# The third expert pair's gate and down weights issued without waiting for the first row gather

### What is the reference?

```python
g_sel = jnp.argmax(softmax(hf @ w_rg + b_rg), axis=-1)          # 1 of 4 groups
pe = softmax(le[rows, g_sel], axis=-1)                          # 8 experts of that group
top_w, top_i = lax.top_k(pe, 2)                                 # 2 of them
...
hid = silu(einsum('nd,edf->nef', hf, w1)) * einsum('nd,edf->nef', hf, w3)
hid = hid * gate[..., None]
y = einsum('nef,efd->nd', hid, w2)
x = x + g2 * y
```

### What was edited?

SyncE no longer waits for `gathered[0]` between the third pair's `w1` and `w3`. Everything else is as it was: `w3` and `w2` of that pair have free slots from the start, so SyncE issues them at once, and the next wait it meets is that for the first pair's `e_up`, ahead of the fourth pair's `w1`.

```diff
@@ load_up(r, p) @@
                 q, after = p % RING, sp.to_reg(PAIRS * r + max(p, 2))
                 for w, name, landed, used in ((0, "w1", w1_in, e_up), (1, "w3", w3_in, e_h)):
-                    if w and p == RING - 1:
-                        sp.wait_ge(gathered[0], 16)
                     sp.wait_ge(small_in, 16)
                     sp.wait_ge(used, after)
```

### What did one profiled run look like?

How to read it: one execution, slowest core, us unless ns; L and a number is a source line. 1 busy time by engine, 2 the same in 40 slices (tenths; PEclk the granted TensorE clock), 3 DMA queues, 4 the chain that set the end, 5 groups by cost and what they waited for, 6 DMA issues and landing times.

```text
span 800.8 us, 13914 instructions
## 1 busy us (share of the span) xinstructions
PE 701.1 (88%) x5337; PEld 562.5 (70%) x5337; DVE 359.8 (45%) x570; ACT 269.7 (34%) x499; POOL 101.3 (13%) x164
## 2 busy tenths in 40 slices
PE   0698999998699999999988999777999989786765
PEld 0297888887599999999978999755555555444431
DVE  1566777766433433444323356642324332332228
ACT  0445655554443445554334542300111110111100
POOL 2013222222000011111110000011121121111320
PEclk9999999999899999999999999978999999999998
DMA  9967588774636795442316347799999999999961
GB/s 315 354 161 233 150 258 242 259 256 139 214 111 189 183 288 159 109 108 82 97 34 195 105 141 287 272 377 358 418 416 417 417 417 419 417 418 417 401 188 65
DMA packets 134024, 201.92 MB, mean 252 GB/s; under 512 B 11641, under 2 KB 115977, under 8 KB 120920
## 3 DMA queue, kind: packets, MB, share of 16 engines
q1 hardware_dynamic: 126040, 188.32, 66.7%
q0 software_dynamic: 6048, 11.08, 4.0%
q10 hardware_dynamic: 1888, 1.86, 0.8%
HBM read 193.80 MB, written 18.12 MB: 265 GB/s over the span
## 4 chain that ended last, share of the span: by engine, by line
PE 43%; SPq 17%; issue 16%; ACT 7%; DVE 6%; DMA 5%; DVEq 2%; ACTq 2%; POOL 2%; POOLq 1%
PE ps L616 20%; SPq L528 10%; PE ps L611 7%; PE ps L612 6%; PE ps L613 6%; SPq L538 5%; DMA e_w<-in_w 4%; ACT w_hi L1218 3%; DVE w_lo L1553 2%; DMA raw<-in_w_in 1%; SPq L437 1%; ACT sig_r L1352 1%; ACT z_na L1399 1%; DVEq L1801 1%; ACTq L1351 1%
## 5 line engine op out<-in xcount | busy, mean ns | idle before, releaser
L616 PE MATMUL ps<-e_w,xgT 128*64 128x256 f32 x1024 | 120.2, 392 | 17.2 <-DMA e_w<-in_w 12.4
L616 PEld LDWEIGHTS ps<-e_w,xgT 128*64 128x64 f32 x1024 | 79.9, 141 | 54.2 <-issue 26.4
L611 PE MATMUL ps<-hT_hi,w_hi 128*128 128x320 f32 x320 | 102.3, 320 | 3.0 <-DVE w_lo L1553 2.8
L1553 DVE TENSOR_TENSOR w_lo<-raw,w_hi 128x2048 fp32r<-128x2048 f32 (+1 forms) x26 | 68.1, 2619 | 76.4 <-ACT w_hi L1218 76.4
L612 PE MATMUL ps<-hT_lo,w_hi 128*128 128x320 f32 x320 | 99.5, 311 | 0.0
L613 PE MATMUL ps<-hT_hi,w_lo 128*128 128x320 f32 x320 | 99.5, 311 | 0.0
L616 PE MATMUL ps<-e_w,hidT 128*64 128x512 f32 x256 | 61.4, 622 | 8.3 <-issue 5.9
L1921 DVE TENSOR_SCALAR h_e<-h_e 128x256 f32<-128x256 f32 x16 | 6.4, 401 | 137.3 <-ACT h_e L1467 137.3
L1218 ACT ACTIVATE w_hi<-raw 128x2048 fp32r<-128x2048 f32 (+1 forms) x26 | 56.4, 2170 | 29.0 <-PE ps L613 25.7
L611 PEld LDWEIGHTS ps<-hT_hi,w_hi 128*128 128x128 f32 x320 | 60.7, 190 | 5.5 <-issue 4.1
L613 PEld LDWEIGHTS ps<-hT_hi,w_lo 128*128 128x128 f32 x320 | 60.8, 190 | 0.0
(11 more groups left out here) (280 smaller groups left out, 1283.6 us busy)
## 6 DMA issues: line engine op xcount, KB each, us to landing
e_w<-in_w SPq DMA_DIRECT2D x94, 1024.0 KB, 24.1
raw<-in_w_in SPq DMA_DIRECT2D x45, 512.0 KB
ada_late<-in_w_ada SPq DMA_DIRECT2D x16, 1024.0 KB, 7.1
ada_first<-in_w_ada SPq DMA_DIRECT2D x8, 1024.0 KB, 21.5
raw<-in_w_in SPq DMA_DIRECT2D x8, 1024.0 KB
raw<-in_w_oa SPq DMA_DIRECT2D x4, 1024.0 KB
raw<-in_w_ob SPq DMA_DIRECT2D x4, 1024.0 KB
raw<-in_w_out SPq DMA_DIRECT2D x4, 1024.0 KB
```

Of the source, the lines that this page charges most:

```text
L611: nc.tensor.matmul(out, lhs_hi, rhs_hi, start=first, stop=False, skip_group_check=True)
L616: return nc.tensor.matmul(out, lhs, rhs, start=first, stop=last, skip_group_check=True)
L1553: V.tensor_tensor(w_lo[j][:, :, 0:width], raw[j][:, :, 0:width], f32(w_hi[j][:, :, 0:width]), ALU.subtract).then_inc(split_done, 1)
```

### How long did it take before?

| | |
|---|---|
| time, median of 3 (lowest to highest) | 800.55 us (800.41 to 801.5) |
| profiled execution: time, span | 802.58 us, 800.8 us |
| busy share PE / DVE / ACT / POOL | 88% / 45% / 34% / 13% |
| weight issues: number, size, median to landing | 94, 1024 KB each, 24.1 us |
| DMA rate in the page's slices from 560 to 740 us | 416 to 419 GB/s |
| SyncE's wait at L528 for the first gather (`xg<-h_rows,idx`) | 23.5 us, once, from about 518 us |
| last weights landed, by the chain of waits | 774 us |

### What was predicted before the run?

The prediction took the weight stream to bound the kernel: about 10 us of it lost where 5.3 were, net 4.5 us slower, giving 805.0 us, range 801.0 to 808.5.

### Faster or slower?

New time over old: 1.0065, so slower.

The kernel became slower: 802.99 us median of 12 runs (801.79 to 809.23), where the kernel before took 799.86 us beside it. The ratio over these runs is 1.0065, 95% interval 1.0042 to 1.0088, that is about 5.2 us. The two medians by themselves lie closer, 3.1 us or 0.39% apart: eight of the twelve runs after took 801.8 to 803.5 us and four took 805.9 to 809.2. That it is slower is clear (the slowest of the twelve runs before took 801.72 us); by how much is known only roughly, some 3 to 5 us.

A forecast was written before the change was run, and what follows sets the result against it.

The forecast's parts named there:

- 4.5 us more: Whole kernel: about 10 us of weight stream lost where 5.3 were, net 4.5 us slower; slower by over 0.2% given 0.78.
- The end is set by the weight stream: From 560 us the queues move some 417 GB/s without a gap until the last weights land at 774 us.
- The hole of 5.3 us: Weight stream between 538 and 546 us: about 2.2 MB or 5.3 us missing, filled by 4.2 MB issued at 518 us.
- The gather lands 6.5 us later: First gather, asked for at 538.8 us, runs beside a full stream instead of an empty queue and lands 6.5 us later.
- Idle time and a lower clock on TensorE add about 1 us: Ahead of the first expert product TensorE idles, then runs at a lower clock: perhaps 1 us on top of 6.5.
- the prediction had 7.5: Shift of TensorE's products and the weight releases behind them: 6.5 us from the gather and perhaps 1 us more.
- The stream dry again from 549 to 557.5 us and for some 2 us later, about 10 in all: Late releases leave the weight stream dry to about 557.5 us, then some 2 us before the fifth pair's weights: about 10.
- The other side, a quick gather and 798 us: If the gather keeps near 3.4 us, fifth pair's weights flow from about 562, kernel about 798 us; over 0.2% faster: 0.08.

### Why was the prediction right?

The prediction put the end at the weight stream and asked which holes in it the change fills and opens. It forecast 4.5 us more; the medians lie 3.1 us apart and the ratio makes it 5.2.

The main cause of the loss (ratio 1.0065) is that the first row gather now runs beside weights that the change puts in the DMA queue ahead of it. It lands 8.4 us behind its issue in place of 3.4, TensorE's first expert product starts 5.8 us late, and that product is what releases the ring's buffers for the next weights. With the same weights queued but the first gather left out, the kernel took 796.99 us, 0.9979 of the kernel before (interval 0.9957 to 1.0001); with the gather left quick but the first product made 5.8 us late by fillers, the kernel before took 1.0073 of its time (1.0047 to 1.0100).

**The end is set by the weight stream: right.** In both traces the chain of waits from some 620 to 635 us on consists of weight issues and ends in the last transfer. From the first gather's issue to the last weights' landing it is 235.2 us before and 239.3 after; 232.3 where the first gather was left out. One part of the step is too strong: the queues do not move 417 GB/s up to the last landing but 330 in the last 31 us (344 after), so the end of the stream leaves room in which a part of a hole can be made up.

**The hole of 5.3 us (5.2 by its rows) is filled: right.** Behind the router the stream had run at 61 to 98 GB/s for 6 us; after the change it stays at 406 to 430 from 532 to 550 us.

**The gather lands 6.5 us later: right in kind, too large.** It was taken from the median of all gathers, 10.0 us, against 3.4 with an empty queue. The gather took 8.4 us from issue to landing, and the transposes, which need only these rows, started 8.49 us behind the issue instead of 3.53, so 5.0 us later. The working took every gather but the first to run beside the stream; in the kernel before the second, issued 1.4 us behind the first, still took 3.4 us and the third 6.8, and after the change the first three took 8.4, 9.0 and 7.9. About half of the 5.0 us passes before the gathers' queue moves its first packet: 4.2 us behind the issue after the change, 1.7 before.

**Idle time and a lower clock on TensorE add about 1 us: too small.** TensorE idled for 6.22 us, the granted clock fell to 0.50 (1.2 GHz), the time from the transposes' start to the product's grew by 0.8 us, and the product took 1.45 more. The second product came 7.2 us late in all, and the prediction had 7.5: the two misses cancel, which is luck.

**The stream dry again from 549 to 557.5 us and for some 2 us later, about 10 in all: right in kind, too small.** The trace shows 9.0 and 3.5 us, 12.5 in all, so 7.2 more than before. Of these the stretch from the gather's issue to the last landing shows 4.1, near the forecast 4.5 net. Most of the difference can be named: in that execution the router took 1.6 us longer, so that the stream had moved that much more ahead of the gather (27.3 us from the second pair's first weights to the gather's issue, 25.7 before); and in the last transfer's stretch of some 30 us the stream ran at 344 GB/s where it had been 330 before, which gives back 1.1 us ((88 x 31.0 - 74 x 30.4) / 418). Whether the longer router belongs to the change is open: with fillers in the changed kernel it took 27.2 us too, but with the same weights queued and the first gather left out 25.8, and the code up to there is the same.

**The other side, a quick gather and 798 us: the right condition.** With the first pair's rows already in place, the first product started 5.04 us behind the issue of the first gather that was left, the stream was dry for 3.0 us, and the time was 796.99 us.

What stays open is the share of each part, and the size. Runs whose second product came 5.4 to 7.2 us late lost 0.28 to 0.73%, with intervals of about 0.2% to either side, and not in the order of that lateness: with 2.1 MB queued in place of 4.2 the loss was 0.28% at 5.4 us, and with fillers alone 0.73% at 5.8 us. With fillers in the changed kernel the transposes were at full clock, the product was not, and the time lay between (1.0033), so the clock's part is not separated. The single traces do not give the timed sizes back: the last weights landed 4.1 us later than before behind the gather's issue in the changed kernel, but 1.4 with the product made late by fillers alone, which cost about as much time (803.28 us).

### What carries over to other kernels?

A hole in a stream that otherwise runs full is not always waste: look at which small transfer goes through it, and who waits for that transfer. If the transfer releases the engine that frees the stream's own buffers, filling the hole gives back less than the delay takes, so first compare that transfer's quickest and median time to landing in the profile. To test it, take the small transfer away with the stream left as it is, and delay its consumer alone with the stream as it was; together they name the cause without any change of the queue.

### What did the runs show of the hardware?

Gathers issued by GpSimd overtake the weights that SyncE has queued, but are not free of them: 9.8 to 10.0 us median to landing in every run, where the weights took 23.9 to 24.4. At best they took 3.3 to 4.0 us, where one met an empty queue, 4.4 with half of the weights queued, and 7.4 us where none met an empty queue. The Trainium skill, "DMA: Bandwidth & Descriptors", section "Queues, rings and completion order", says that each DMA engine takes turns between the queues for which it has work, a packet at a time. The traces agree in part. In the changed kernel, from 548 us on, weights and gathers moved side by side (79% and 17% of the engines' time from 548 to 549 us). But for 4.2 us behind the first gather's issue (543.89 to 548.1 us) the gathers' queue moved no packet while the weights' ran full. It was 4.2 to 4.3 us in every run that had weights queued there, against 1.7 in the kernel before, where none were; what holds the first packet back no run shows.

The granted clock fell from 1.00 to 0.50 behind 6.2 us without work on TensorE, and also behind 3.4 us (transposes 1.09 us in place of 0.68). It fell too where fillers had run up to 1.1 us ahead of the transposes: 0.68 and 0.50 in the two stretches behind them. After fillers with no idle time ahead of the transposes the product took its 7.13 us, behind 11.4 us of them in the kernel before and behind 5.0 where the first gather was left out.
